# Latent attention of a two-layer decode step: plain fp32 value products in the prompt stage, and a new order of fetching and turning rope keys and pages in the decode stage

## The diff under test

In the prompt stage the values and the turned probabilities are each kept once, in fp32 (`v_all`, `p_T`), and `values` is one plain matmul for each block of keys. `low_turned` and the low part of the values are gone, and what waited for them waits for ACT's copy. SP copies the query rows of the first two decode pairs as soon as the last pair's queries are there, ahead of the last `spill`, and POOL fetches the rope keys of decode steps 0 and 1 once three pairs are written out; the end of the stage waits for both. In the decode stage rope is piece 0, the pages of the two sequences have semaphores of their own, and DVE turns the rope keys of step x + 1 before `maximum(x)` and its pages, sequence by sequence, after it.

```diff
@@ prompt_attention @@
-        v_hi, v_lo = sb("v_hi", [P, 8, 2 * P], F32R), sb("v_lo", [P, 8, 2 * P], F32R)
+        v_all = sb("v_all", [P, 8, 2 * P])
-        pt_hi, pt_lo = sb("pt_hi", [P, 8, 2 * P], F32R), sb("pt_lo", [P, 8, 2 * P], F32R)
+        p_T = sb("p_T", [P, 8, 2 * P])
...
+                sp.wait_ge(d_ev, NPAIR * D_N)
+                for pr in range(2):
+                    copy_queries(sp, a, pr, qr_in)
                 sp.wait_ge(o_out, NPAIR * 8)
-                spill(2 * NPAIR - 2)
-                sp.wait_ge(spilled, 16 * NPAIR)
+                spill(2 * NPAIR - 2, last_spilled)
+                sp.wait_ge(spilled, 16 * (NPAIR - 1))
+                sp.wait_ge(last_spilled, 16)
+                sp.wait_ge(qr_in, 16 * 32 * 2)
+                sp.wait_ge(kpe_first, 16 * 4)
+            @block.gpsimd
+            def _(pool):
+                pool.wait_ge(spilled, 16 * (NPAIR - 1))
+                for x in range(2):
+                    load_rope_keys(pool, io, u_T, a, x, kpe_first)
...
-                    low(1, 10, v_lo[:].rearrange("p (a b) n -> p a (b n)", a=4), region(1),
-                        v_hi[:].rearrange("p (a b) n -> p a (b n)", a=4))
...
-                        low_turned(s)
...
-                        pe.wait_ge(pt_lo_d, pr * GROUPS + first_group(s + 1))
+                        pe.wait_ge(pt_sb, pr * GROUPS + first_group(s + 1))
...
-                            mm = split_matmul(pe, bank[:, 6 + bp % 2, q], v_hi[:, j, v], v_lo[:, j, v],
-                                              pt_hi[:, j, q], pt_lo[:, j, q], j == 0, j == top)
+                            mm = pe.matmul(bank[:, 6 + bp % 2, q], v_all[:, j, v], p_T[:, j, q], start=(j == 0), stop=(j == top))
@@ decode_attention, gpsimd @@
                 for x in range(SLOTS):
                     load_ckv(x)
-                    if x < 2:
-                        load_kpe(x)
-                for x in range(2, STEPS):
-                    pool.wait_ge(kt_set, 2 * (CPS * (x - 2) + CPS))
-                    load_kpe(x)
-                    if x + 1 < STEPS:
-                        pool.wait_ge(v_quad, 4 * (x - 2) + 4)
-                        load_ckv(x + 1)
+                for x in range(STEPS - 2):
+                    for s in range(2):
+                        pool.wait_ge(kt_set[s], CPS * x + 1)
+                    load_rope_keys(pool, io, u_T, a, x + 2, kpe_in[x % 2])
+                    if x + SLOTS < STEPS:
+                        pool.wait_ge(v_quad, 4 * x + 4)
+                        load_ckv(x + SLOTS)
@@ decode_attention, vector @@
+                turn_keys(0)
                 dve.wait_ge(new_s, 1)
...
-                for n in range(RING):
+                for n in range(1, RING):
                     turn_keys(n)
-                ahead = RING
                 for x in range(STEPS):
-                    for n in range(ahead, min(CPS * x + RING + CPS - 1, CPS * STEPS)):
-                        turn_keys(n)
-                    ahead = CPS * x + RING + CPS - 1
+                    turn_keys(CPS * x + RING)
+                    if x + 1 < STEPS:
+                        turn_keys(CPS * (x + 1))
                     maximum(x)
-                    if ahead < CPS * STEPS:
-                        turn_keys(ahead)
-                        ahead += 1
+                    if x + 1 < STEPS:
+                        for s in range(2):
+                            for cp in range(1, RING):
+                                turn_keys(CPS * (x + 1) + cp, (s,))
```

More of the change, by code:

```diff
@@ L789, in divide @@
                                           ).then_inc(pn_done, 1)
[L791 to L799, removed]
                     def gate(bp):
@@ L924, in _, with copy_queries, load_rope_keys @@
                     pe.wait_ge(e_done, pr * STEPS + STEPS)
-                    pe.wait_ge(pt_lo_d, pr * GROUPS + GROUPS)
+                    pe.wait_ge(pt_sb, pr * GROUPS + GROUPS)
                     pe.wait_ge(o_out, pr * 8 + 8)
+def copy_queries(sp, a, pr, copied):
+    qr, half = a["qr"], H * NTOK
+    for r in range(4):
+        rows = slice(32 * r, 32 * r + 32)
+        for q in range(4):
+            sp.dma_start(qr[rows, pr % 2, q:q + 5:4, :],
+                         a["qlat"][32 * q:32 * q + 32, :, 2 * pr:2 * pr + 2, :].rearrange("p c b q -> p c (b q)")).then_inc(copied, 16)
+        for s in range(2):
+            for e in range(2):
+                sp.dma_start(qr[rows, pr % 2, 8 + e, half * s:half * s + half],
+                             a["qpe"][ROPE * s + 32 * e:ROPE * s + 32 * e + 32, pr, half * s:half * s + half]).then_inc(copied, 16)
+def load_rope_keys(pool, io, u_T, a, x, loaded):
+    pr, g = divmod(x, GROUPS)
+    for s in range(2):
+        at = 2 * GROUPS * pr + 2 * g + s
+        pool.indirect_dma_start(u_T[:, 8 + 2 * (x % 2) + s, 0:NP], None, io["cache_kpe"][0].rearrange("n (q j) c -> (n q) (j c)", q=PPP),
+                                bass.IndirectOffsetOnAxis(a["parts"][:, at:at + 1], 0)).then_inc(loaded, 16)
 def decode_attention(nc, bank, io, k, u_T, a, outs):
@@ L964, in decode_attention @@
         lsum = lambda pr: l_new[:, pr:pr + 1]
-        ckv_in = [sem(f"ckv_in{i}") for i in range(SLOTS)]
+        ckv_in = [[sem(f"ckv_in{i}_{s}") for s in range(2)] for i in range(SLOTS)]
         kpe_in = [sem(f"kpe_in{i}") for i in range(2)]
@@ L980, in _ @@
                 sp.dma_start(ckv_new, outs[4][0].rearrange("b t c -> t b c")).then_inc(new_in, 16)
[L982 to L996, removed]
                 for pr in range(2, NPAIR):
                     sp.wait_ge(kt_used, CPS * GROUPS * (pr - 1))
-                    queries(pr)
+                    copy_queries(sp, a, pr, qr_in[pr % 2])
                 sp.wait_ge(kt_used, CPS * STEPS)
@@ L1186, in scores @@
                     pr, g = divmod(x, GROUPS)
-                    if g == 0:
-                        pe.wait_ge(qr_in[pr % 2], 32 * 16 * (pr // 2 + 1))
+                    if g == 0 and pr >= 2:
+                        pe.wait_ge(qr_in[pr % 2], 32 * 16)
                     if x:
@@ L1192, in scores @@
                         n = CPS * x + cp
-                        pe.wait_ge(kt_set, 2 * n + 2)
+                        for s in range(2):
+                            pe.wait_ge(kt_set[s], n + 1)
                         for hb in range(2):
-                            cb = 2 * cp + hb
+                            cb = 2 * ((cp - 1) % CPS) + hb
                             for r in range(4):
@@ L1201, in scores @@
                                     mm = pe.matmul(bank[half, r, :], qr[rows, pr % 2, cb, half], keys,
-                                                   start=(cb == 0), stop=(cb == 2 * CPS - 1), tile_position=(32 * r, HALF * s))
+                                                   start=(cp == 0 and hb == 0), stop=(cp == CPS - 1 and hb == 1), tile_position=(32 * r, HALF * s))
                         mm.then_inc(kt_used, 1)
@@ L1755, in build @@
             a["kpe_s"] = own("kpe_new", [P, NS])
+            a["qr"] = own("q_rows", [P, 2, 10, P])
             a["parts"] = own("page_parts", [P, NB * GROUPS], I32)
```

57 lines of the change are left out of this document (27 added, 30 removed).

## The program it belongs to

```python
s = einsum('bthc,blc->bhtl', q_lat, ckv) + einsum('bthr,blr->bhtl', q_pe, kpe)   # times SM_SCALE
p = softmax(causal_mask(s))
o = einsum('bhtl,blc->bthc', p, ckv)
```

## The kernel as it stood

| | us |
|---|---|
| median of three runs | 1817.2 |
| the profiled execution, its own time | 1814.61 |
| its span, first to last instruction | 1812.8 |
| start of the first pair of heads to the start of the decode stage | 356 to 775 |
| decode stage | 775 to 1210 |
| the rest (output projection, recurrent layer) | 1210 to 1813 |

### Its profile

How to read it: one execution, slowest core, us unless ns; L and a number is a source line. 1 busy time by engine, 2 the same in 40 slices (tenths; PEclk the granted TensorE clock), 3 DMA queues, 4 the chain that set the end, 5 groups by cost and what they waited for, 6 DMA issues and landing times. The chain is left out here.

```text
span 1812.8 us, 26109 instructions
## 1 busy us (share of the span) xinstructions
PE 1433.7 (79%) x10731; PEld 1138.1 (63%) x10731; DVE 785.7 (43%) x1099; ACT 521.2 (29%) x741; POOL 152.1 (8%) x132
## 2 busy tenths in 40 slices
PE   4679998598988889717878878779969999750697
PEld 1279997377776777613444444447849999750485
DVE  0151010547373645626666656523236620349532
ACT  3321112134242433301111111223333232463332
POOL 0000000000000000020111111001220000025122
PEclk7769999699999989958889888889979999875799
DMA  9921110210010100092666655225321110100322
GB/s 328 341 59 36 46 35 25 60 30 1 23 29 23 29 23 0 0 357 46 238 242 236 244 233 233 117 89 167 120 69 47 46 46 12 47 0 0 131 96 78
DMA packets 98192, 180.39 MB, mean 100 GB/s; under 512 B 14245, under 2 KB 68395, under 8 KB 94026
## 3 DMA queue, kind: packets, MB, share of 16 engines
q1 hardware_dynamic: 88906, 95.50, 16.5%
q0 software_dynamic: 9216, 83.89, 11.7%
HBM read 162.10 MB, written 14.65 MB: 98 GB/s over the span
## 5 line engine op out<-in xcount | busy, mean ns | idle before, releaser
L80 PE MATMUL bank<-in_x_hi,in_w_hi 128*128 128x272 f32 x992 | 289.2, 291 | 19.2 <-DVE in_x_lo L413 19.2
L81 PE MATMUL bank<-in_x_lo,in_w_hi 128*128 128x272 f32 x992 | 289.1, 291 | 0.0
L82 PE MATMUL bank<-in_x_hi,in_w_lo 128*128 128x272 f32 x992 | 288.7, 291 | 0.0
L80 PEld LDWEIGHTS bank<-in_x_hi,in_w_hi 128*128 128x128 f32 x992 | 189.3, 191 | 19.4 <-issue 19.3
L82 PEld LDWEIGHTS bank<-in_x_hi,in_w_lo 128*128 128x128 f32 x992 | 189.0, 190 | 0.0
L81 PEld LDWEIGHTS bank<-in_x_lo,in_w_hi 128*128 128x128 f32 x992 | 188.9, 190 | 0.0
L1201 PE MATMUL bank<-u_T,q_rows 32*64 32x512 f32 x2560 | 156.2, 640 | 33.2 <-DMA q_rows<-qpe_blocks 33.2
L1096 DVE STREAM_TRANSPOSE u_T<-ckv_pages 128x1024 f32<-128x1024 f32 x128 | 147.4, 1209 | 69.1 <-DMA ckv_pages<-in_cache_ckv,page_parts 68.7
L403 DVE TENSOR_TENSOR in_w_lo<-in_w_raw,in_w_hi 128x1024 fp32r<-128x1024 f32 x31 | 38.0, 1225 | 239.4 <-ACT in_w_hi L355 239.3
L1201 PEld LDWEIGHTS bank<-u_T,q_rows 32*64 32x64 f32 x2560 | 55.8, 144 | 124.1 <-issue 87.0
L80 PE MATMUL bank<-out_w_hi,out_g_hi 128*128 128x512 f32 (+1 forms) x288 | 115.0, 399 | 13.0 <-DVE out_w_lo L1428 13.0
(11 more groups left out here) (259 smaller groups left out, 2534.8 us busy)
## 6 DMA issues: line engine op xcount, KB each, us to landing
u_T<-in_w_ada SPq DMA_DIRECT2D x12, 2048.0 KB, 14.5
in_w_raw<-in_r_w_in SPq DMA_DIRECT2D x16, 512.0 KB, 3.8
in_w_raw<-in_a_w_in SPq DMA_DIRECT2D x15, 512.0 KB, 4.0
x_tiles<-in_x_prompt SPq DMA_DIRECT2D x8, 512.0 KB, 9.6
g_mid<-u_T SPq DMA_DIRECT2D x4, 1024.0 KB, 4.0
out_w_raw<-in_a_w_o SPq DMA_DIRECT2D x8, 512.0 KB, 7.0
u_T<-g_mid SPq DMA_DIRECT2D x8, 512.0 KB, 5.9
out_x_in<-in_x_prompt SPq DMA_DIRECT2D x8, 512.0 KB
```

Source lines behind the costliest of these rows:

```text
L80: pe.matmul(out, w_hi, x_hi, start=start, stop=False)
L81: pe.matmul(out, w_hi, x_lo, start=False, stop=False)
L82: return pe.matmul(out, w_lo, x_hi, start=False, stop=stop)
```

## On the chip

The kernel now needs 4.8% less time.

The changed kernel takes **1727.3 us** (median of 4 runs, 1726.3 to 1729.6) against 1815.7 us for the kernel before in the same comparison: ratio 0.9515, 95% interval 0.9494 to 0.9535. The forecast was 1718 us in a range of 1694 to 1752. The profiled execution took 1726.3 us, its span is 1724.5, and the granted clock is 0.902 on average, before 0.889.

The account below looks back on a forecast made before the run. PE was taken to bound the prompt's head pairs, a chain of waits the decode stage; 25 + 31.7 + 31.8 + 8 - 0 = 96.5 us off 1814.6 gave 1718 us, range 1694 to 1752.

Parts of the forecast that it names:

- Value products: Prompt stage: one plain fp32 matmul in place of three products saves 0.17 us per 256-column width, 25 us in all.
- 1.6 us for the longest: Sign in the new profile: the longest value product of the prompt stage takes 1.6 us, before 2.90.
- four passes: Rival, prompt stage: a plain piece costs four single products, a loss of about 18 us; 1761 us, 2%.
- Waits of the prompt stage: PE's 42.3 us of listed waits tied to DVE's remainders: a quarter stays, 31.7 us are gained.
- the prompt waits stay: Rival, prompt stage: as much waiting on divisions and copies comes back; 1750 us, 8%.
- PE's clock: Rival, prompt stage: plain fp32 value products take the clock to the 1.2 GHz level; 1886 us at half, 1%.
- Query rows and rope keys fetched early: End of the prompt stage: SP's 64 copies and POOL's four rope loads do not delay the last spill; cost 0.
- Opening: Decode stage's start: with queries and rope there the pages decide, and `maximum(0)` starts 31.8 us earlier.
- The loop: Decode loop: rope keys release `maximum`, two steps take 45.9 us in place of 47.0; 8 us gained.
- rope becomes the worse wait: Rival, decode loop: rope keys land as late as the slowest row, losing 54 us; 1780 us, 4%.
- the loop becomes PE's: Rival, decode loop: rope keys come in time, every step takes 17.9 us, 78 us gained; about 1648 us, 6%.

Follow-up runs that it names:

- the run with the waits alone: The changed kernel, with DVE again forming a remainder of the turned probabilities that nothing reads and PE waiting for it; 1776.4 us, ratio 0.9780.

## Review

### Why the prediction was right, and where it was off

Direction, range and most steps held; the time came out 9.3 us above the forecast. That it came so near is in part luck: in the profiles the value products lie 35 us to the bad side of their term (10 us dearer in place of 25 cheaper), the waits 15 to the good side (46.6 in place of 31.7), and the opening, the loop and what was not in the sum another 12. The steps in their order:

- **Value products: this step failed.** The prediction took a plain fp32 matmul of 256 columns as 0.216 us from "32 matmuls in 7.07" and so a gain of 25 us. Those 32 are records of 16 matmuls (eight blocks of 128 tokens, two latent pieces of 128): a matmul is 0.43 us, against some 0.36 for three products: in the kernel before, one piece starts at 738.32 and the next at 738.67. The eight of 1.09 us, taken for plain products of 128 columns, are transposes, which leave one record each. So the sign "1.6 us for the longest" did not come; it takes 3.34 us. At equal waits the runs show a loss of 5 to 10 us in place of the gain. The rival "four passes" had the arithmetic, at 2%, and was set aside by that same misreading (its 0.12 us is the distance of starts; 2.90 us over 22.5 widths are 0.13); its time of 1761 us did not come because the waits gave more. The Trainium skill ("FP8 and Floating Point Precision", TensorE Precision Notes) states four passes for true FP32 and no time for them; 0.43 us is 3.6 times the 0.12 us of one of the three products, and so nearer to four than the 1.8 times that 0.216 us would be; the passes themselves show in no trace here. Where the prediction set the row against the page, the row had been misread.
- **Waits of the prompt stage.** 31.7 us were predicted; PE's listed idle time fell from 42.3 to 11.2, by 31.1, and what is late next is ACT's copy, as said. What was not in the sum is the clock: by the run with the waits alone they are worth 49 us, 46.6 of them in this stage, and 20.3 of these are faster work. That covers a good part of the step that failed: 56.7 us were predicted for the two together, and 46.6 - 10.0 = 36.6 came. So the rivals "the prompt waits stay" and "PE's clock" did not come either; the clock went the other way, 0.99 in place of 0.97.
- **Query rows and rope keys fetched early.** Cost 0, as predicted, with nine us to spare. Taken back singly, the rows are worth 31.8 us and the rope keys 14.9.
- **Opening.** 31.8 predicted, 33.9 measured. The first scores start at 753.10, 11.2 us after the stage's start, where the prediction had 13.5 (789 on the old clock), and DVE's `maximum(0)` is at 767.46, 25.5 us after it, in place of 59.0 before.
- **The loop.** 45.9 us for two steps predicted; 45.5 measured, 273.1 us over six pairs of steps from 792.29 to 1065.41. It is released by the rope keys, as predicted: pages issued at 792.29, keys used at 808.91, 16.6 us, and in the six such bursts up to 1065.41 16.6 to 18.8, on average 17.7, where 17.4 were taken. The gain is 12.7 in place of 8: from 47.1 (on average before) to 45.5 it is 11.3 over seven pairs of steps, and the rest lies at the ends of the stretch. The rival "rope becomes the worse wait" did not come; it had 26.3 us (3.73 + 22.6) in place of those 16.6 to 18.8.
- **The rival "the loop becomes PE's"** did not come, for the reason given against it, POOL's order. The run that changes this order alone shows it: with it, steps take 17.9 us. (DVE's new order is needed for it as well; without that, two steps take 44.2.) The rival's 1648 us and the 9.3 us by which the forecast was short make 1657; measured were 1662.4.
- **Not in the prediction**: 5.2 us net outside the changed parts, inside what profiles differ by, but for the 2.6 at the end of the decode stage: in the stretch behind the last value products the granted clock is 1.00 in place of 0.64, and the 32 records of its output products take 3.75 us in place of 6.33.

### What to carry to other kernels

Before a mean is taken from a merged row, count the instructions in the code: a trace may record one instruction more than once. A transfer can be late because of where it stands in its queue: rope keys that wait for somebody else's slot cost this loop 65 us, and moving them is the edit of a few lines. On an in-order engine, put what the longest chain waits for ahead of work that can wait: `maximum` ahead of the page turns was worth 56 and 65 us.

### What the runs showed that was not expected

Removing waits of PE gave more than the waits. With the waits in, PE's unchanged 1872 records took 375.2 us in place of 354.9, since the granted clock was 0.95 in place of 0.99, and a product after a sparse stretch ran at 0.55. In all four pairs the last product took 6.33 to 6.48 us. The kernel before shows it too: in one such product, at 662.3 to 666.2, behind a stretch in which PE was busy 3.0 of 7.0 us, the granted clock was 0.50, the lower level, and each of its products took some 0.21 us in place of 0.12. Its windows rows:

```profile
655.20:662.20 7.00, 3.01 (x16) 2.38 (x15) 3.79 (x7) 2.95 (x5) 0.00 (x0) 0.74 0.00 0
662.30:666.20 3.90, 3.90 (x18) 3.90 (x19) 0.00 (x0) 0.41 (x1) 0.00 (x0) 0.50 0.00 0
```

Two edits in the loop are worth more together than apart: each alone takes the 1782.9 us of neither to 1727.3, both take it to 1662.4, 9 us more than their sum, since then no transfer ends the chain.
